# Squaring the Hyena filters' taps on ScalarE in place, with the norm summed over one tile, in a two-layer hybrid encoder

### Which function is being tuned?

```python
def hyena_filters(seqlen, w1, b1, w2, b2, w3, freq):
    ...
    filt = (h @ w3.astype(F32)).reshape(seqlen, HY_ORDER, 2, W_H)
    ...
    filt = filt * jnp.exp(-t_norm[:, None, None, None] * deltas)
    fwd, bwd = filt[:, :, 0], filt[:, :, 1]
    k = jnp.concatenate([fwd, jnp.zeros_like(fwd[:1]), bwd[:0:-1]], axis=0)
    k = k * lax.rsqrt(jnp.sum(k * k, axis=0, keepdims=True) + EPS)
    return jnp.fft.rfft(k, axis=0)

def mixer_hyena(p_h, conv_w, f_w1, f_b1, f_w2, f_b2, f_w3, f_freq, bias, w_out):
    v, x1, x2 = jnp.split(short_conv(p_h, conv_w), 3, axis=-1)
    k_f = hyena_filters(p_h.shape[1], f_w1, f_b1, f_w2, f_b2, f_w3, f_freq)
    z = x1 * fft_conv(v, k_f[:, 0], bias[0])
    z = x2 * fft_conv(z, k_f[:, 1], bias[1])
    return z @ w_out
```

### Which lines change?

VectorE no longer squares the taps. When it has made the sums and differences, ScalarE squares `k_fb[o]` in place, one direction at a time. VectorE then adds the two directions into `k_sq` (128x1024) and the second tile to the first (128x512), and TensorE sums over the partitions of the one tile that is left, with four products in place of eight. In the first order VectorE's part also moves behind the last two decays of the second filter and the merges of `mla_o` 0 and 1; in the second order it stays where it was. ScalarE squares the second order's taps after the turned signal's copies and ahead of `odd_times(0)`.

```diff
+                def squared_taps(o):
+
+                    sc.wait_ge(*vec["k_sd"](l, 2 * o + 2))
+                    for z in range(2):
+                        sc.activation(k_fb[o][:, z], k_fb[o][:, z], ACT.Square).then_inc(*act["k_sq"].rise())
+
...
+                squared_taps(0)
                 tap_spectrum(0)
                 signal(0)
+                squared_taps(1)
                 odd_times(0)
                 tap_spectrum(1)
...
                 def squared_taps(o):
-                    if o:
-                        v.wait_ge(*act["k_root"](l, o))
-                    step(v.tensor_tensor(k_sq, k_fb[o][:, 0], k_fb[o][:, 0], ALU.mult))
-                    link(v.tensor_tensor(spec[:, 0:2], k_fb[o][:, 1], k_fb[o][:, 1], ALU.mult))
-                    result("k_sq", v.tensor_tensor(k_sq, k_sq, spec[:, 0:2], ALU.add))
+                    v.wait_ge(*act["k_sq"](l, 2 * o + 2))
+                    link(v.tensor_tensor(k_sq, k_fb[o][:, 0], k_fb[o][:, 1], ALU.add))
+                    result("k_sq", v.tensor_tensor(k_sq[:, 0], k_sq[:, 0], k_sq[:, 1], ALU.add))
...
                 even_odd_taps(0)
-                squared_taps(0)
                 for name, i in KF_HEADS[HEADS - 1]:
                     decayed(int(name[2]), i)
                 merge(("mla_o", 0), 2, 0)
                 merge(("mla_o", 1), 2, 1)
+                squared_taps(0)
                 tap_spectrum(0)
                 even_odd_taps(1)
                 squared_taps(1)
...
                     for ch in range(WT):
-                        for t in range(TT):
-                            ins = pe.matmul(b[:, ch:ch + 1], k_sq[:, t, ch * P:(ch + 1) * P], ones[:, 0:1], start=t == 0, stop=t == TT - 1)
+                        ins = pe.matmul(b[:, ch:ch + 1], k_sq[:, 0, ch * P:(ch + 1) * P], ones[:, 0:1], start=True, stop=True)
                     finish(ins)
```

More of the change, by code:

```diff
@@ L213 @@
 SCALAR = dict(odd=4, turned=2, root=4, u=4, ph=18, kraw=2, pa=6, mid=WT, latent=2,
-              gate=BRANCH * KT, wave=32, size=32, turns=32, qcopy=4, knope=4, v=4, exp=24, probT=12, o=8, filt=2, k_root=2,
+              gate=BRANCH * KT, wave=32, size=32, turns=32, qcopy=4, knope=4, v=4, exp=24, probT=12, o=8, filt=2, k_sq=4, k_root=2,
               k_dft=8, seq=4, gelu=1, glu=4, xa_qk=4, rexp=2, h_tok=4, back=QUADS, hg=2 * QUADS,
@@ L219 @@
               spec=8, z=4, x=12, sel=1, pick=TT * QUADS, flag=1, rmax=1, r12=1, wpick=TT * QUADS, hid=QUADS, yrow=QUADS)
-VECTOR_STEPS = 388
+VECTOR_STEPS = 386
 READY = dict(s5_exp=2, s5_sin=2, s5_col=1, s5_bT=4, s5_cT=4, s5_arg=2, s5_rows=1, s5_b=1, s5_c=1, s5_turned=9)
```

### What does the profiler show before the change?

One profiled execution on the slowest core, in us unless ns is written; L12 is line 12 of the kernel. 1 busy time (PEld: TensorE's weight loads), 2 busy tenths in 40 slices (PEclk: granted clock), 3 DMA queues, 4 the chain that ended last, 5 costly groups with the idle time before them and its releaser, 6 DMA issues.

```text
span 1479.7 us, 21495 instructions
## 1 busy us (share of the span) xinstructions
PE 1337.8 (90%) x8923; PEld 1042.7 (70%) x8923; DVE 750.4 (51%) x1455; ACT 468.3 (32%) x940; POOL 34.5 (2%) x57
## 2 busy tenths in 40 slices
PE   7999999999999996777699999999999999876677
PEld 6778888866888863444478888888678898543345
DVE  6887987668832330200239868774896224010002
ACT  3633577353101320210044336762620022110002
POOL 7000000000000000000010000000000000000000
PEclk9999999999999998899899999999999999988789
DMA  9754555432276399999955454444204836999984
GB/s 238 189 134 132 181 140 143 106 129 86 83 258 222 143 383 419 421 419 419 379 184 171 113 151 120 138 136 149 93 29 161 336 115 280 408 418 419 421 351 191
DMA packets 168617, 333.26 MB, mean 225 GB/s; under 512 B 39081, under 2 KB 125687, under 8 KB 145730
## 3 DMA queue, kind: packets, MB, share of 16 engines
q1 hardware_dynamic: 165794, 326.65, 61.6%
q0 software_dynamic: 2144, 4.59, 1.3%
q10 hardware_dynamic: 576, 0.57, 0.1%
HBM read 328.76 MB, written 4.06 MB: 225 GB/s over the span
## 4 chain that ended last, share of the span: by engine, by line
PE 69%; DMA 20%; DVE 7%; ACT 2%; issue 1%; SPq 1%; DVEq 0%; ACTq 0%
PE psum L1749 44%; DMA wide<-in_moe_w_up 19%; PE psum L2180 7%; PE psum L1816 2%; PE psum L2114 2%; PE psum L2013 2%; PE psum L1976 1%; PE psum L1839 1%; PE psum L1803 1%; PE psum L2170 1%; PE psum L2209 1%; PE psum L2202 1%; PE psum L2045 1%; PE psum L1850 1%; DVE arena L1332 1%
## 5 line engine op out<-in xcount | busy, mean ns | idle before, releaser
L1749 PE MATMUL psum<-hT,ring 128*128 128x256 f32 x2464 | 542.2, 380 | 1.3 <-DVE hT L1206 1.3
L1749 PEld LDWEIGHTS psum<-hT,ring 128*128 128x128 f32 x2464 | 463.4, 189 | 76.6 <-issue 13.3
L2180 PE MATMUL psum<-wide,arena 128*32 128x256 f32 x1024 | 82.7, 494 | 99.2 <-DMA wide<-in_moe_w_up 99.2
L1640 DVE TENSOR_TENSOR arena<-arena,psum 128x256 f32<-128x256 f32 x16 | 9.8, 610 | 255.6 <-PE psum L2180 255.6
L2180 PEld LDWEIGHTS psum<-wide,arena 128*32 128x32 f32 x1024 | 39.2, 141 | 141.1 <-DMA wide<-in_moe_w_up 104.0
L1749 PE MATMUL psum<-wide,ring 128*128 128x256 f32 x512 | 113.2, 380 | 0.0
L725 ACT ACTIVATE arena<-psum 128x512 f32<-128x512 f32 (+2 forms) x76 | 41.2, 553 | 212.8 <-PE psum L1749 165.5
L1749 PEld LDWEIGHTS psum<-wide,ring 128*128 128x128 f32 x512 | 96.5, 190 | 14.2 <-issue 1.6
L998 ACT ACTIVATE arena<-psum 128x512 f32<-128x512 f32 x32 | 19.1, 597 | 264.2 <-PE psum L2170 264.2
L1332 DVE TENSOR_TENSOR_SCAN arena<-s_col,arena 128x256 f32<-128x256 f32 x128 | 81.1, 675 | 0.1
L1661 DVE COPY rope_t<-psum 128x512 f32<-128x512 f32 x16 | 11.1, 692 | 116.5 <-PE psum L2202 116.5
(11 more groups left out here) (388 smaller groups left out, 1982.0 us busy)
## 6 DMA issues: line engine op xcount, KB each, us to landing
ring<-in_w_in SPq DMA_DIRECT2D x64, 1024.0 KB, 5.8
wide<-in_moe_w_up SPq DMA_DIRECT2D x14, 4096.0 KB, 23.9
ring<-in_moe_w_down SPq DMA_DIRECT2D x48, 1024.0 KB, 18.2
gates<-in_moe_w_gate SPq DMA_DIRECT2D x32, 1024.0 KB, 19.5
ring<-in_s_w_glu SPq DMA_DIRECT2D x8, 1024.0 KB, 5.1
ring<-in_w_mix_out SPq DMA_DIRECT2D x8, 1024.0 KB, 5.0
ring<-in_xa_w_kv SPq DMA_DIRECT2D x8, 1024.0 KB, 7.0
memT<-in_moe_w_down SPq DMA_DIRECT2D x8, 1024.0 KB, 18.3
```

The lines of the kernel that those rows point to most:

```text
L1749: ins = pe.matmul(out, w[:, k, c0:c0 + m], rhs[:, k, :], start=k == 0, stop=k == nk - 1)
L2180: ins = pe.matmul(psum[rows, b, 0:FF], hg[:, k, rows], weights(e, k), start=k == 0, stop=k == KT - 1)
```

### How long did it take before?

| | |
|---|---|
| time, median of 3 runs | 1483.23 us (1483.04 to 1484.87) |
| the profiled execution's own time | 1481.7 us |
| its span in the profile | 1479.7 us |
| TensorE matmul busy | 1337.8 us, 90% |
| VectorE busy | 750.4 us, 51% |
| ScalarE busy | 468.3 us, 32% |
| chain that ended last | TensorE 69%, DMA 20%, VectorE 7%, ScalarE 2% |
| mean of a VectorE tensor_tensor over 128x512 | 0.69 us |

### What happened to the run time?

The kernel needs nearly the same time, 0.20% more.

The changed kernel takes 1486.04 us, median of 13 runs (1483.97 to 1488.13), beside 1483.04 us of the kernel before in the same comparison (13 runs, 1481.98 to 1486.08). The ratio is 1.0020 with a 95% interval of 1.0012 to 1.0027: slower by 1.8 to 4.0 us, a small difference, but one that the interval tells from none. The profiled execution took 1486.14 us.

A forecast was written before the change was run, and what follows sets the result against it. TensorE was taken as nearly always on the chain of waits, ScalarE and VectorE close behind. VectorE's +2.0 us less 1.0 of slack gave +1.0 per layer, about +2.1 in all: 1485.3 us, within 1482.6 to 1488.2.

The forecast's parts named there:

- First order, the spectrum copies late by 1.5 us: Filters' transform: sums behind the second merge come at 346.8, ScalarE's four copies end about 349.0, signal's transform starts 1.5 us later.
- First order, the halved products save nothing: Column sums on TensorE fall from 1.68 to 0.84 us, but ScalarE's table load hides the saving.
- Second order, VectorE late by 2.0 us: VectorE starts 1.5 us late, then squares' wait and adds take 4.1 us where three passes took 3.6.
- Second order, TensorE late by 0.7 us: TensorE's signal transform starts 1.5 us late; here the saved 0.84 us of column sums counts, leaving +0.7.
- A slack of 1.0 us in both layers: VectorE's 1.0 us wait for TensorE before the convolved output absorbs part of its delay, leaving +1.0 us per layer.
- The rival of a longer pause: TensorE's longer pause stretches the signal's transform, another 1.5 us per layer, giving 1488.3 us; chance of slower 0.38.

### Why was the prediction right in sum, and where one step missed?

The forecast was 1485.3 us, between 1482.6 and 1488.2, with 0.52 for "the same" and 0.38 for slower. The measured time is 1486.04 us beside 1483.04 before, ratio 1.0020 (1.0012 to 1.0027): slower by 3.0 us where 2.1 were forecast. Below, a layer's stage is the time from the first product of the projection `mla_o` 0 to the second turning of the signal, in which all that the change touches lies; it took 41.98 and 41.20 us in the two layers before, 43.15 and 43.16 after.

**The main cause** is where VectorE's two additions stand in the first order. They lie behind a merge that cannot begin before TensorE has ended a projection (VectorE waited 1.18 us for it), so the sums come at 346.67 us in place of 343.06, and ScalarE may not copy the spectrum over the taps before that. Moving those additions alone in front of the two merges took the stages from 43.15 and 43.16 us to 41.64 in each, 3.03 of the 3.13 us that the change had added. With only the first order changed, late sums and all, the stages were 43.38 and 43.37 us and the kernel took 1486.8 us beside 1483.56. The whole times show less than the stages: with the additions moved forward the kernel took 1485.0 us, still 1.4 above before.

**First order, the spectrum copies late by 1.5 us: right.** The sums were forecast at 346.8 and came at 346.67; the copies were forecast to end at 349.0 and ended at 348.77, 1.53 us later than before when counted from the stage's start. The signal's transform, forecast 1.5 us late, began 15.37 us after the stage's start in place of 14.02, +1.35.

**First order, the halved products save nothing: right within 0.2 us.** The saving is hidden behind ScalarE's table load of 1.28 us, which starts right after the last spectrum copy, before the column sums have ended. With the halved products alone, in the kernel before, the transform started 0.18 us earlier of the 0.84 removed.

**Second order, VectorE late by 2.0 us: right.** VectorE began the first order's combination 12.87 us after the stage's start in place of 11.34, +1.53, because it waits for the copies. From the stage's start to its combination of the signal's spectrum it took 22.82 us in both layers, and 20.86 and 20.87 before: +1.96 and +1.95. The rest, about 0.45, is the hand-over of the squares to ScalarE and back: VectorE waits 2.14 us for them and then adds for 1.92, where three passes took 3.67. The stages say the same: 41.64 us with the sums early and ScalarE squaring, 41.19 in the kernel before with four products in place of eight, where VectorE makes three passes; in both VectorE came last.

**Second order, TensorE late by 0.7 us: less in layer 1, and off the path.** In layer 1 TensorE began the projection behind the second column sums 31.54 us after the stage's start, 31.25 before: +0.3. It then waited 0.65 us for VectorE. In layer 2 it was 31.75 in place of 29.61, +2.1, and TensorE still waited 0.44 us for VectorE.

**A slack of 1.0 us in both layers: the step that missed.** VectorE's wait of 1.0 us for TensorE, just before it makes the convolved output, was read in layer 1 and used for both layers. In layer 1 it was there, and the stage grew by 1.17 us where 1.0 was forecast, so it took up 0.8 of VectorE's 1.96. In layer 2 VectorE was already the later one before the change: TensorE waited 0.63 us for it at the step back in time. There nothing took up the delay, and the stage grew by 1.96 us. Twice 1.0 should have been 1.0 and 2.0, which is 3.0 us.

The reason for the difference is TensorE's granted clock in the signal's transform. The busy times by stretch, of the kernel before in layer 1 and layer 2, show it in the column PEclk, 0.54 of full speed at the start of the transform in layer 1 and 1.00 in layer 2, for the same eight products, 5.35 and 3.70 us:

```profile
core 0: us, PE busy (x) PEld busy (x) DVE busy (x) ACT busy (x) POOL busy (x), PEclk, DMA share, GB/s
...
350.00:352.00 2.00, 1.77 (x2) 0.84 (x3) 1.77 (x5) 0.18 (x1) 0.00 (x0) 0.54 0.04 8
...
1073.00:1075.00 2.00, 2.00 (x6) 0.81 (x5) 1.97 (x3) 0.60 (x1) 0.00 (x0) 1.00 0.00 0
```

The slow transform in layer 1 made TensorE late, and that lateness was VectorE's slack. It is not a property of the code: by an estimate from these rows, a transform of 3.70 us in both layers would have made the change cost 1.96 us twice, 3.9, and a slow one in both 1.17 twice, 2.3. So that the forecast came within 0.9 us was in part luck. The Trainium skill, in "TensorE: Matmul & The Clock Gate", Part 1, says that a gate passes either half or all of the pulses of a 2.4 GHz clock, according to how busy the engine has been; the trace agrees, with 0.50 and 1.00 in the stretches that lie wholly within one level; 0.54 is a mean over a stretch that holds both.

**The rival of a longer pause: a slower transform came in layer 2, and cost nothing.** The forecast's way to 1488.3 us was that TensorE's longer pause would slow the signal's transform by 1.5 us a layer. In layer 1 it took 5.18 us, no longer than before. In layer 2 TensorE waited 2.49 us in place of 0.69, the granted clock was 0.50 where it had been 1.00, and the transform took 5.40 us in place of 3.70; that the pause brought this about is not shown, as the speed also differs after equal pauses. These 1.7 us lie inside TensorE's wait for VectorE, which is still there at the step back in time (0.44 us), so the stage is as long as in layer 1. Of the changed kernel in layer 2:

```profile
1078.00:1080.00 2.00, 2.00 (x4) 0.74 (x3) 2.00 (x2) 0.00 (x0) 0.00 (x0) 0.50 0.00 0
```

**What became of the work saved.** VectorE's 6.0 us and the halved products bought nothing on the path: with four products in place of eight in the kernel before, only layer 1 gained, 0.79 us, until VectorE's pace of 41.2 us a stage was reached, and the whole time did not differ from before (ratio 1.0005, 0.9996 to 1.0014). With the additions ahead of the merges the changed kernel's stages sum to 83.28 us beside 83.18 before, so the exchange of VectorE's passes for ScalarE's, halved products included, is worth nothing in the stages even without the late sums.

What stays open: with the additions ahead of the merges the whole kernel was 1.4 us above before (0 to 2.7 by its interval), and the stages explain 0.1 of it. The rest of the span varied between 1396.5 and 1401.8 us among five profiled executions, one of each kernel, and the kernels are the same there. How often the transform runs slowly in executions that were not profiled is open too.

### What carries over to other kernels?

Before a result is moved behind other work on its engine, look at what that other work waits for: a merge that TensorE releases passes TensorE's time on to whoever waits for the result. Read the slack in every layer or repetition before multiplying, as the same code had 1.0 us in one layer and none in the other. Handing a pass to an idle engine adds a wait of its own: 2.14 us here for two squares, which with the additions left made VectorE 0.45 us later than doing the work itself. Look for other work that the giver can do meanwhile.

### What did the runs show of the hardware?

Whether the granted clock drops in the eight products of the signal's transform is not decided by the pause before them alone. In one execution of the kernel before, after a pause of 0.69 us, it was 0.54 at their start in one layer (5.35 us) and 1.00 in the other (3.70 us). After 1.41 us they took 5.40 and 5.25 us with the additions ahead of the merges, and 3.70 us in both layers with the halved products in the kernel before, though TensorE's work just ahead of them is the same (0.95 us of column sums and 1.18 us of turning). After 2.49 us they took 5.18 to 5.40 us in all four cases, two layers of the changed kernel and two of the kernel with the first order alone changed.

Square brought no table load of its own: ScalarE's largest group of loads has 46 before and 46 after, the other groups have equal counts too, and the squares' line has activations only. The Trainium skill, in "ScalarE: Activation LUTs", section "Table sets: the hidden batching unit", says that cheap functions such as identity and abs lie in every set; Square behaved here as one of them. A square over 128x1024 took 1.04 to 1.06 us on ScalarE, and 1.22 to 1.23 on VectorE.
